# Four pieces of the modulation move from VectorE to GpSimd, and an early reduction moves up one block

**Trace summary.** One profiled execution on the slowest core, in us unless ns is written; L12 is line 12 of the kernel. 1 busy time (PEld: TensorE's weight loads), 2 busy tenths in 40 slices (PEclk: granted clock), 3 DMA queues, 4 the chain that ended last, 5 costly groups with the idle time before them and its releaser, 6 DMA issues.

```text
span 711.9 us, 15114 instructions
## 1 busy us (share of the span) xinstructions
PE 634.1 (89%) x5905; PEld 348.9 (49%) x5905; DVE 339.1 (48%) x794; ACT 232.0 (33%) x600; POOL 176.3 (25%) x201
## 2 busy tenths in 40 slices
PE   0799999899998997999999349999999999999991
PEld 0446544445444444555557325555555555555550
DVE  4513999456777957777662622222222222222220
ACT  5312201258887114555457101221122212222110
POOL 3033781000000001000003022344444444344431
PEclk9999999989999999999998559999999999999996
DMA  7999438711205359400048992999999999999924
GB/s 220 387 313 290 131 118 292 239 60 36 81 1 177 115 188 267 124 2 1 1 180 293 408 361 81 370 382 380 378 377 379 378 382 375 379 383 384 331 35 133
DMA packets 83508, 167.55 MB, mean 235 GB/s; under 512 B 4149, under 2 KB 26321, under 8 KB 83457
## 3 DMA queue, kind: packets, MB, share of 16 engines
q1 hardware_dynamic: 71856, 145.78, 56.6%
q0 software_dynamic: 11472, 21.00, 11.8%
q10 hardware_dynamic: 128, 0.04, 0.0%
HBM read 155.52 MB, written 12.60 MB: 236 GB/s over the span
## 4 chain that ended last, share of the span: by engine, by line
PE 66%; DVE 17%; issue 6%; DMA 4%; ACT 4%; SPq 1%; POOLq 0%; DVEq 0%
PE bank L1598 23%; PE bank L1621 12%; PE bank L1516 7%; PE bank L1408 7%; DMA ring<-in_w_mod_dram 4%; PE bank L1333 3%; DVE acct L880 3%; DVE gax L880 3%; PE bank L1606 2%; PE bank L1493 2%; PE bank L1479 2%; PE bank L1468 2%; DVE pre L898 2%; PE bank L1611 2%; PE bank L1297 1%
## 5 line engine op out<-in xcount | busy, mean ns | idle before, releaser
L1408 PE MATMUL bank<-ring,hx 128*128 128x512 f32 x256 | 115.0, 605 | 2.7 <-DVE mix L933 2.7
L482 POOL DMA_INDIRECT out_quarters<-pre,cur_s x44 | 69.6, 1582 | 146.9 <-ACT cur_s L742 124.4
L1244 DVE TENSOR_TENSOR pre<-pre,bank 128x128 f32<-128x128 f32 x44 | 12.7, 288 | 161.9 <-ACT pre L719 147.2
L1408 PEld LDWEIGHTS bank<-ring,hx 128*128 128x128 f32 x256 | 49.0, 194 | 60.2 <-issue 59.5
L1598 PE MATMUL bank<-pre 128*32 128x256 f32 x1248 | 75.0, 386 | 2.1 <-DVE pre L1240 1.4
L1598 PE MATMUL bank<-ring,pre 128*32 128x256 f32 x1152 | 67.6, 380 | 0.2
L1516 PE MATMUL bank<-ring,mix 128*128 128x512 f32 x128 | 61.8, 604 | 0.2 <-DVE mix L1038 0.2
L1598 PEld LDWEIGHTS bank<-pre 128*32 128x32 f32 x1248 | 41.7, 111 | 26.8 <-issue 3.0
L719 ACT ACTIVATE pre<-bank 128x128 f32<-128x128 f32 x44 | 12.2, 278 | 118.6 <-PE bank L1598 118.6
L1598 PEld LDWEIGHTS bank<-ring,pre 128*32 128x32 f32 x1152 | 37.7, 110 | 22.4 <-issue 1.4
L1333 PE MATMUL bank<-hx,ring 128*128 128x256 f32 (+1 forms) x128 | 43.7, 502 | 1.4 <-DVE hx L858 1.4
(11 more groups left out here) (282 smaller groups left out, 1019.5 us busy)
## 6 DMA issues: line engine op xcount, KB each, us to landing
pre<-in_exp_w_dram SPq DMA_DIRECT2D x28, 1024.0 KB
ring<-in_exp_w_dram SPq DMA_DIRECT2D x24, 1024.0 KB
ring<-in_w_mod_dram SPq DMA_DIRECT2D x16, 1024.0 KB, 5.1
pre<-in_exp_w_dram SPq DMA_DIRECT2D x8, 2048.0 KB
ring<-in_exp_w_dram SPq DMA_DIRECT2D x6, 2048.0 KB
ring<-in_w_in_dram SPq DMA_DIRECT2D x5, 2048.0 KB, 16.8
ring<-in_w_mod_dram SPq DMA_DIRECT2D x4, 2048.0 KB, 19.4
mix<-in_exp_w_dram SPq DMA_DIRECT2D x6, 1024.0 KB
```

Of the source, the lines that this page charges most:

```text
L482: g.indirect_dma_start(out=acc_dram, out_offset=bass.IndirectOffsetOnAxis(ap=cur_s[par][:].bitcast(U32), axis=0), in_=ysb[par], in_offset= ...
L1408: ins = te.matmul(B[bank][:, :], hxT[:, k, P * j:P * (j + 1)], slot[:, k, :], start=(k == 0), stop=(k == KD - 1))
```

**Old kernel.**

| what | before |
|---|---|
| median of 3 runs | 713.67 us (711.71 to 713.79) |
| profiled execution | 713.67 us, span 711.9 us |
| TensorE busy | 634.1 us, 89% |
| VectorE busy | 339.1 us, 48% |
| ScalarE busy | 232.0 us, 33% |
| GpSimd busy | 176.3 us, 25% |
| chain that ended last, by engine | TensorE 66%, VectorE 17%, issue 6%, DMA 4%, ScalarE 4% |

**Computes.**

```python
sh_ax, sc_ax, g_ax, sh_fx, sc_fx, g_fx = split(silu(c) @ w_mod + b_mod, 6)
hx = rms(x, norm_mix) * (1 + sc_ax) + sh_ax
q, k, v, u, g = split(hx @ w_in)                   # context likewise, without q and g
ya = neighbourhood_attention(q, k, v, k_ctx, v_ctx, bias)   # window of 8 x 16, plus all context keys
yb = gelu(g) * bidirectional_rglru(conv(u))
x  = x + g_ax * (concat(ya, yb) @ w_out)
hx = rms(x, norm_ffn) * (1 + sc_fx) + sh_fx
x  = x + g_fx * moe(hx)                            # 16 experts, the two best of one group
```

**Modification.** GpSimd takes pieces 12 to 15, behind its transfers of V and x: one multiplication of all 2048 elements of each partition by broadcast columns of silu(c), in place, three halving additions, and one addition into `gfx`. VectorE drops them and does the last `reduced(3)` right behind piece 11. TensorE's first `reduce_mod` moves from behind the four blocks of the g projection to behind the third of them. TensorE waits for the shifted V rows at the first pair of heads and no longer at the fifth.

```diff
@@ GpSimd, behind the transfers of V and x
+            pool.wait_ge(macc, 12)
+            for n in range(12, NP):
+                pool.wait_ge(psem[n % 2], 16 * (n // 2 + 1))
+                dst, src = gfx[:, PW * (n % 4):PW * (n % 4 + 1)], piece(n)
+                link(g.tensor_tensor(src, src, cs[:, :, 0:1].to_broadcast([P, KD, PW]), ALU.mult))
+                for h in (4, 2, 1):
+                    link(g.tensor_tensor(src[:, 0:h, :], src[:, 0:h, :], src[:, h:2 * h, :], ALU.add))
+                g.tensor_tensor(dst, dst, src[:, 0, :], ALU.add).then_inc(macc, 1)
@@ VectorE, behind the recurrence
-            for n in range(12, NP):
-                mod_piece(n)
-                if n == 13:
-                    reduced(3)
+            reduced(3)
@@ TensorE, g projection: for m in range(MW)
                 project_g(slot, m)
-
-            reduce_mod(0)
+                if m == 2:
+                    reduce_mod(0)
@@ TensorE, values(p)
-                if p == MW:
+                if p == 0:
                     pe.wait_ge(vodd_in, 32)
```

**Predicted.** The prediction took TensorE to set the first scores and limit later pairs, with VectorE's probability scaling on the chain beside GpSimd. It summed 713.7 + 2 (early reduction) + 6 (VectorE beside GpSimd) to about 721.5 us, range 714 to 730.

**After the run.** Change in run time: +2.3%.

The changed kernel takes 730.62 us (729.05 to 731.42, 4 runs) against 713.73 us (711.71 to 714.64, 4 runs), a ratio of 1.023 with a 95% interval of 1.0206 to 1.0254. That is 16.9 us more; 721.5 was forecast, with a range up to 730.

What follows compares the result with a forecast made beforehand.

Steps and rivals of the forecast that it cites:

- VectorE's loss beside GpSimd: Attention: VectorE slows beside GpSimd's longer instructions, with probability scaling on the chain; 1.2 us on each of five pairs, 6 us.
- TensorE does not take over later: Later pairs of heads: TensorE was forecast to take over as the limit, so only five pairs were charged 1.2 us each.
- The early reduction: Before the fourth g block: TensorE idles about 5.3 us for piece 5; most is absorbed before the recurrence, about 2 us pass.
- the strongest way to a faster kernel: Early idle replaces a later one, GpSimd hardly disturbs VectorE, no TensorE pause before the recurrence: about 711 us; faster, chance 0.12.
- Nothing gained where VectorE drops four pieces: Ahead of the first scores: dropping pieces 12 to 15 gains almost nothing, as VectorE already idles 6.03 us waiting for TensorE.
- The earlier wait for the shifted V rows: TensorE's wait at the first pair of heads, forecast to cost nothing.
- The later expert fetch: Expert weights fetched later because of the moved pieces, forecast to cost nothing.

**Why the prediction had the side right and the size wrong.**

**The main cause.** With the four pieces on GpSimd alone, and TensorE's order as before, the attention took 120.65 us instead of 106.14, and the same 14.5 us appear with the whole change. With the same sums in instructions of 256 elements, all else as in the changed kernel, the attention took 108.99 us and the kernel 715.73 us. So the loss comes from VectorE's instructions that wait for long GpSimd instructions: over five pairs of heads, four of them beside GpSimd, the scaling of ten blocks of probabilities took 16.3 us instead of 4.4, and five additions of two elements 4.4 us instead of 0.8. The Trainium skill ("SBUF — State Buffer", section "SBUF: two separate sides") describes it so: one of the engines gets the shared pair of ports for a whole instruction, and the other blocks. These traces agree, with waits that end where a GpSimd instruction ends: the addition of the row sums, begun at 282.51, ended at 283.37, GpSimd's multiplication at 283.36.

**The step that failed: VectorE's loss beside GpSimd, put at 1.2 us on each of five pairs of heads, 6 us in all.** It measured 14.5 us on four pairs, which took 9.80, 9.07, 9.06 and 9.07 us instead of 5.39, 6.33, 5.40 and 5.40. In each of the last three, the waits are 3.7 us: 0.70 for the addition of the row sums (0.86 instead of 0.16) and 2.98 for the two scalings (3.86 instead of 0.88); in the first they are 4.4. That VectorE suffers was foreseen; the size was read from a stretch in which GpSimd ran instructions of 0.65 us, while the new ones last 0.72 to 3.68 us, and each pair waits for three of them. The engines also fall into step, and no term of the sum stood for that: GpSimd is hardly delayed, its piece takes 9.07 us, and VectorE, released at an end, comes back one piece later at the same place. (The terms of the forecast, 713.7, 2 and 6, add up to 721.7; it said about 721.5.)

**TensorE does not take over later.** The prediction let the cost end where TensorE becomes the limit. With GpSimd's long instructions held back until after the seventh pair, in that very stretch, the kernel took 725.12 us and six pairs there 49.8 us instead of 39.3, because a pair beside GpSimd takes about 9 us, which is longer than TensorE's 6.55.

**The early reduction, forecast at 5.3 us of idle time of which about 2 pass through: confirmed.** The first scores began 1.7 us later with the whole change and 1.96 us later with the two changes of order on TensorE alone. TensorE idled 5.41 us for piece 5. Most of the rest was absorbed because a pause of 4.3 us before the recurrence is gone. That the early idle would replace a later one was also a condition of the strongest way to a faster kernel, forecast at 711 us; it came true, without a gain.

**Nothing gained where VectorE drops four pieces: confirmed.** Its pause ahead of the first scores grew from 6.03 to 14.12 us.

**The earlier wait for the shifted V rows costs nothing: only half true.** In the changed kernel it does not show. With the changes of order on TensorE alone the kernel took 717.83 us (ratio 1.0071): TensorE stood 1.8 us waiting for the copies, which take 11.2 us to land there and 4.8 us in the changed kernel, where 4 MB of expert weights that were issued beside them are fetched later.

**The later expert fetch costs nothing: no loss shows.** The stretch behind the attention took 337.1 us instead of 340.2 with the whole change, and 338.2 with the pieces on GpSimd alone.

**What stays open.** The 3.1 us that the profiled execution gave back behind the attention go with a granted clock of 0.85 instead of 0.75 in the 28 us behind it; why the clock differs there was not tried. The clock also differs between executions of the changed kernel: those under 728 us had 0.950 or 0.951 over the whole run, the others 0.944 to 0.948. With the changes of order on TensorE the first pair of heads took 6.2 us instead of 5.4 even where no piece ran on GpSimd beside it, at a granted clock of 0.51 to 0.53 instead of 0.68; what lowers it there is open too.

**What to carry to other kernels.**

Work moved to an idle GpSimd is not free if the VectorE instructions beside it are of the kinds that waited here: additions with both inputs in SBUF, and the scaling of 512 elements from SBUF to SBUF. Look at which of them lie on the chain, and count for each a wait of at most the length of GpSimd's current instruction. If it must run there, cut it: at 256 elements an instruction the same work cost 2.9 us in the attention instead of 14.5, though GpSimd took a third longer. And before moving work off an engine, see whether that engine is idle behind it anyway.

**What the runs showed of the hardware that was not expected.**

- An addition of two elements per partition waits for GpSimd as well as a long one does: 0.16 us alone, up to 2.23 us on the chain beside GpSimd's long instructions.
- VectorE's additions with one input in PSUM (0.42 us), its reductions from PSUM or SBUF (0.42 us) and its maximum of two columns (0.21 us) did not wait at all.
- GpSimd's multiplication of 2048 elements took 3.63 us on average and its halving additions 2.34, 1.33 and 0.79 us for 1024, 512 and 256 elements; cut into 256, a multiplication took 0.64 and an addition 0.75 us.
- With 4 MB of expert weights fetched later, other transfers were shorter: the copies of V took 4.8 instead of 10.4 us, those of x 10.1 instead of 18.4.
